# Recurrence of a decoder layer: the spread of Bh, exclusive sum, bonus row and v's shifted sum over the engines

## The chip, the cores and the metric

One core of a Trainium2 chip runs the whole layer as one program. The metric is device time in microseconds, from the first to the last instruction of an execution, and the median of the timed executions is what counts. TensorE (PE) multiplies matrices into PSUM, VectorE (DVE), ScalarE (ACT) and GpSimd (POOL) work on rows of 128 partitions, and SyncE (SP) issues the DMAs of this stage. Each engine runs its own list of instructions in order and waits on semaphores for the others.

## What is computed

The layer norms x, projects it, runs differential attention and an RWKV-7 time mixing side by side, and then an output projection, a mixture of experts and a gated embedding. The change is inside the time mixing only, which the reference defines by a step over all 2048 positions (8 heads of 64):

```python
def step(state, inp):
    r_t, w_t, k_t, v_t, a_t, b_t = inp
    sa = jnp.einsum('bhvk,bhk->bhv', state, a_t)
    state = (state * w_t[:, :, None, :] + sa[..., None] * b_t[:, :, None, :]
             + v_t[..., None] * k_t[:, :, None, :])
    y = jnp.einsum('bhvk,bhk->bhv', state, r_t)
    return state, y
...
r = zr + (token_shift(zr) - zr) * mu_rkv[0]      # k and v likewise
kk = kk * lax.rsqrt(jnp.maximum(jnp.sum(kk * kk, axis=-1, keepdims=True), 1e-24))
y = rwkv7_scan(r, decay, k, v, -kk, kk * a)
y = ((y - mu) * lax.rsqrt(var + GN_EPS)).reshape(B, S, H * N)
bonus = jnp.sum(r * k * r_k.astype(f32), axis=-1, keepdims=True) * v
y = y + bonus.reshape(B, S, H * N)
return (y * g).astype(h.dtype)
```

## The kernel before

The function `phase_rwkv` does the recurrence in 16 tiles of 128 positions, each of two chunks of 64. A step `i` does three things at once, interleaved in each engine's list: the "main" part of tile i, the "prep" part of tile i+1 (buffers with index n), and the "tail" (norm, bonus, gate) of tile i-1. Steps -1, 15 and 16 run only some of them.

The order is written out by hand. `PE_JOBS`, `ACT_EV`, `DVE_EV` and `POOL_EV` name the jobs of each engine in their order; each job ends by adding one to its engine's semaphore, and another engine waits for the count of that job and step. A job that a step leaves out becomes an empty drain that still counts.

Main part, on PE: `G3`, `G1`, `G2` (products of the turned rows), then five levels that fill a triangular inverse T: `Tr` (transposes of T), `Xa`, `Xb`, `TXa`, `TXb`. Between them stand `W`, `MR`, `NN`, `cum`, `S0`, `Y0`, `S1`, `Y`, `D`. ACT copies `Tr`, `X`, `W`, `NN`, `Y0`, `D` out of PSUM; DVE merges `G3` and `TX` into T with a mask (L1579), masks `G1` and `G2` (L1591), and forms the state (L1604, L1608). The last level ends with `X5` (PE, L1767), and then the four jobs `T0` to `T3` (L1813) turn the prepared rows of the next tile, Ah, Rh, Bh and Kh, each into one PSUM bank that ACT copies into `c_cT`. The next step's `G3` waits for the copy of `T3`. A bank is used again when the copy of its last job is done (`bank_of`, `before_in_bank`): `cum` and the `T` jobs alternate between banks 6 and 7, so T2 waits for the copy of T0.

Prep part: PE sums the decays of the tile by a product (`cum`); ACT takes exp of it twice (`P`, `iP`) and copies the sum itself (`cumsb`, L1534); POOL subtracts a tile from it (`ex`, c_cum, L1402) so that it becomes the exclusive sum, and ACT takes exp of that (`Pex`, L1542). POOL adds the shifted halves of r and v (L1409 and job `rkv`), forms `rk`, `rsk`, `Rh`, `b`, `Kh`, and k's sum and `kk0` of the tile after. DVE forms `kp`, `ssk`, `bon` (L1645, the bonus factor by head), `kkn`, `Ah` (L1656), `Bh` (L1657, b times iP) and `V` (v less its mean by head, L1667 to L1671). POOL forms `bv`, the bonus row: v times `bon` (L1455).

Tail: DVE forms y, its squares' sum `s2`, then `yn` (L1673) with POOL's `rsy`; POOL then multiplies and adds four rows (`yo`, ending in `out`).

The helper `mul` records nearly all POOL operations on L1402, and `evac` all ACT copies on L1486, so rows are told apart by their tiles: c_BA on L1657 is Bh, c_AD on L1656 is Ah, c_rkv on L1402 is v's sum.

Of the kernel before, what the change touches and what calls it, by code (L numbers as in the profile page):

```python
# [14 lines left out]
P = 128  # L15
# [1074 lines left out]
class Events:  # L1090
# [14 lines left out]
    def in_order(self, name):  # L1105
# [14 lines left out]
PREP = PREP_JOBS + ("P", "cumsb", "Pex", "sqk", "V", "kp", "ssk", "kkn", "Ah", "Bh", "bon", "T_init", "rkv", "kk0", "rsk", "ex", "b", "Kh", "Rh", "rk", "bv")  # L1120
ACT_EV = ["sqk", "Tr0", "X1a", "X1b", "Wa", "Wb", "Tr1", "X2a", "X2b", "NN0", "NN1", "Tr2", "X3a", "X3b", "P", "cumsb", "T_init", "Y0",
          "Tr3", "X4a", "X4b", "Pex", "sqy", "D", "Tr4", "T0", "T1", "T2", "T3", "TX5a", "TX5b"]
DVE_EV = ["G3a", "G3b", "G1a", "G1b", "G2a", "G2b", "TX1a", "TX1b", "kp", "MR0", "TX2a", "TX2b", "MR1", "ssk", "S0", "TX3a", "TX3b",
          "bon", "kkn", "S1", "Ya", "Yb", "TX4a", "TX4b", "Ah", "Bh", "X5a", "X5b", "s2", "V", "yn"]
POOL_EV = ["rkv", "rk", "rsk", "ex", "Rh", "b", "Kh", "kk0", "rsy", "bv", "out"]
# [92 lines left out]
def phase_rwkv(nc, t, ident, ahead, spent=()):  # L1218
# [5 lines left out]
    with ExitStack() as ctx:  # L1224
# [32 lines left out]
        def owner(name):  # L1257

            ev = {"cum": "cumsb"}.get(name, name)
            return (AC, ev) if ev in AC.at else (DV, ev)  # L1260
# [22 lines left out]
        def _(sp):  # L1283
# [43 lines left out]
            for i in range(TILES):  # L1327
                after(PE, "cum", i - 1)
                after(PO, "ex", i - 1)
                for k, job in enumerate(("G3b", "G1b", "G2b", "Tr0")):  # L1330
                    after(PE, job, i)
                    load_lora(i + 2, k, 0, sig)
                after(DV, "kp", i - 1)
                for k, job in enumerate(("X1a", "X1b", "Wa", "TX1a")):
                    after(PE, job, i)
                    load_third(i + 2, k, 1, z, "zn")
                for k, job in enumerate(("TX1b", "Wb", "Tr1", "X2a")):
                    after(PE, job, i)
                    load_third(i + 2, k, 1, rkv, "zr")
                after(PO, "Kh", i - 1)  # L1340
                for k, job in enumerate(("X2b", "MR1", "TX2b", "NN1")):
                    after(PE, job, i)
                    load_lora(i + 2, k, 1, a)
                for k, job in enumerate(("Tr2", "X3a", "X3b", "S0")):
                    after(PE, job, i)
                    load_third(i + 2, k, 0, z, "zn")
                if i + 1 < TILES:
                    store_ends(i + 1)
                for k, job in enumerate(("TX3a", "TX3b", "Y0", "S1")):
                    after(PE, job, i)  # L1350
# [12 lines left out]
                for k, job in enumerate(("Yb", "TX4a", "TX4b", "D")):
                    after(PE, job, i)
                    load_third(i + 2, k, 2, z, "zn")
                after(PO, "bv", i - 1)
                after(DV, "bon", i - 1)
                after(DV, "V", i - 1)
                for k, job in enumerate(("Tr4", "X5a", "X5b", "T0")):
                    after(PE, job, i)  # L1370
                    load_third(i + 2, k, 2, rkv, "zr")
# [12 lines left out]
        def _(pool):  # L1384
# [5 lines left out]
            def step(i, s, what, j):  # L1390
# [19 lines left out]
                ev("rkv", pool.drain if added else mul(rkv[n][:, v_], rkv[n][:, v_], z[n][:, v_], ALU.add))  # L1410
# [31 lines left out]
                if "tail" in what:  # L1442
# [26 lines left out]
        def _(act):  # L1469
            def step(i, s, what, j):  # L1470
# [48 lines left out]
                x_(2, "b")  # L1519
                narrow_copy(0)  # L1520
# [16 lines left out]
                ev("T_init", lambda: nc.scalar.copy(T[n][:], i64[:].unsqueeze(1).broadcast_to([P, HV, CK])))
                evac("Y0", Y0[:])
# [3 lines left out]
                ev("Pex", lambda: nc.scalar.activation(Pex[:], cumsb[:], ACT.Exp, scale=-DECAY), (PO, "ex"))  # L1542
# [12 lines left out]
        def _(dve):  # L1555
            dve.wait_ge(cs_p, 1)

            def step(i, s, what, j):
# [98 lines left out]
                ev("Bh", lambda: nc.vector.tensor_tensor(Bh[n][:], bb[:], iP[:], ALU.mult), (PO, "b"), (PE, "NN1"))  # L1657
# [19 lines left out]
        def _(pe):  # L1677
            def step(i, s, what, j):
# [131 lines left out]
                def t_(p):  # L1810
# [4 lines left out]
                    job(f"T{p}", make, (DV, "Ah", 0), (DV, "Bh", 0), (PO, "Kh", 0))  # L1815
# [1365 lines left out]
```

## Time and profile before

| | us |
|---|---|
| median of 3 runs | 3139.29 |
| lowest, highest | 3134.44, 3139.68 |
| the profiled execution | 3134.16 |
| its span in the trace | 3132.5 |

In the profiled execution PE is busy 92% of the span, DVE 67%, ACT 52% and POOL 26%. POOL's share is an average: it is near 90% in the recurrence (about 1245 to 1720 us) and far lower elsewhere. Times of rows count from the span's start. In a row of the timeline stand the start, the duration, the engine, the line, the operation with its output and inputs, and in brackets the idle time of the engine before it with what ended it; "issue" means that nothing that the profile shows ended it.

### The profile page before, as it was taken

How to read it: one execution, taken by the hardware profiler on the slowest of the kernel's cores; microseconds unless marked ns; L12 is line 12 of the kernel's file. 1: busy time of each engine (PE TensorE's matmuls, PEld its weight loads, DVE VectorE, ACT ScalarE, POOL GpSimd, SP SyncE). 2: the span in 40 equal slices, each digit the busy share in tenths (PEclk: the TensorE clock that was granted, in tenths of full speed). 3: DMA queues.
4: the chain of work that ended last, by engine and by line, in shares of the span. 5: the costliest groups of instructions: out<-in, count | busy, mean ns of one | idle time of the engine just before them, and what ended most of it. 6: DMA issues, size and time to landing. Idle time of an engine off the chain costs nothing. (4 is left out here: it accounts for less than half of the span.)

```text
span 3132.5 us, 67529 instructions
## 1 busy us (share of the span) xinstructions
PE 2890.2 (92%) x24094; PEld 2360.4 (75%) x24094; DVE 2089.0 (67%) x3043; ACT 1624.3 (52%) x2683; POOL 806.1 (26%) x1027
## 2 busy tenths in 40 slices
PE   6999999998889986899997999799999999998899
PEld 5777887886566664788886888678788788886687
DVE  4444774222677875688884333589999899988675
ACT  3443211000677875455553211278888888887432
POOL 1000231000213324689985000110110100100442
PEclk9999999999899998899998999799999999999999
DMA  5654445654500200244443765645977966884763
GB/s 170 212 192 184 148 149 209 234 195 158 149 6 12 76 7 25 70 101 102 103 99 96 236 219 194 255 176 222 380 298 282 402 252 254 340 328 186 247 217 128
DMA packets 274052, 572.77 MB, mean 183 GB/s; under 512 B 51824, under 2 KB 87792, under 8 KB 265584
## 3 DMA queue, kind: packets, MB, share of 16 engines
q1 hardware_dynamic: 253152, 494.06, 45.8%
q0 software_dynamic: 11552, 41.95, 3.7%
q10 hardware_dynamic: 9072, 33.03, 2.6%
q8 instruction: 178, 2.92, 0.4%
q14 instruction: 98, 0.80, 0.1%
HBM read 418.42 MB, written 150.54 MB: 182 GB/s over the span
## 5 line engine op out<-in xcount | busy, mean ns | idle before, releaser
L627 PE MATMUL p_z<-w_in_part,hn_split 128*128 128x512 f32 x2304 | 536.8, 393 | 4.5 <-DVE w_in_part L431 4.5
L627 PEld LDWEIGHTS p_z<-w_in_part,hn_split 128*128 128x128 f32 x2304 | 433.9, 189 | 95.1 <-issue 4.9
L1908 DVE TENSOR_TENSOR e_w_part<-w_gate_up_sb,e_w_part 128x1024 fp32r<-128x1024 f32 x380 | 451.7, 1223 | 21.9 <-ACT e_w_part L1903 7.3
L1903 ACT CAST e_w_part<-w_gate_up_sb 128x1024 fp32r x380 | 398.2, 1052 | 120.2 <-PE pe_gate L2763 59.7
L2775 PE MATMUL pe_y<-e_w_part,e_hT 128*128 128x512 f32 x1128 | 270.8, 396 | 13.1 <-DVE e_w_part L1908 13.1
L2763 PE MATMUL pe_gate<-e_w_part,e_xT 128*128 128x512 f32 x1128 | 273.2, 398 | 7.7 <-DVE e_w_part L1908 7.7
L2763 PE MATMUL pe_up<-e_w_part,e_xT 128*128 128x512 f32 x1128 | 263.6, 389 | 0.0
L1908 DVE TENSOR_TENSOR e_w_part<-w_down_sb,e_w_part 128x1024 fp32r<-128x1024 f32 x188 | 218.2, 1221 | 60.2 <-ACT e_w_part L1903 59.9
L2775 PEld LDWEIGHTS pe_y<-e_w_part,e_hT 128*128 128x128 f32 x1128 | 210.0, 190 | 55.1 <-DVE e_w_part L1908 13.3
L2763 PEld LDWEIGHTS pe_gate<-e_w_part,e_xT 128*128 128x128 f32 x1128 | 210.9, 190 | 51.7 <-issue 8.1
L2763 PEld LDWEIGHTS pe_up<-e_w_part,e_xT 128*128 128x128 f32 x1128 | 211.7, 188 | 44.0
L2564 POOL COPY e_idx<-row_tokens 128x1 uint32<-128x1 uint32 (+1 forms) x47 | 30.3, 644 | 706.9 <-PE pe_xT L2740 510.3
L1903 ACT CAST e_w_part<-w_down_sb 128x1024 fp32r x188 | 188.2, 1054 | 9.6 <-PE pe_up L2763 6.9
L1915 PE MATMUL pd_out<-d_w_out_part,d_mixT 128*128 128x512 f32 x768 | 188.5, 402 | 3.3 <-DVE d_mixT L1908 3.3
L1024 PE MATMUL p_scores<-kT_all,qT_all 64*128 64x512 f32 (+3 forms) x768 | 176.6, 514 | 15.9 <-DMA qT_all<-s_qT 9.1
L880 ACT ACTIVATE prob<-p_scores,neg_max 128x640 f32<-128x640 f32 (+5 forms) x240 | 176.7, 744 | 18.9 <-DVE neg_max L953 13.2
L1915 PEld LDWEIGHTS pd_out<-d_w_out_part,d_mixT 128*128 128x128 f32 x768 | 144.2, 191 | 35.5 <-issue 3.7
L1915 PE MATMUL pf_gate<-f_w_gate_high,f_hgT 128*128 128x512 f32 x512 | 164.3, 397 | 0.0
L1066 PE MATMUL p_o<-v_all,attnT 128*128 128x128 f32 x1088 | 152.5, 281 | 9.0 <-issue 7.6
L1066 PEld LDWEIGHTS p_o<-v_all,attnT 128*128 128x128 f32 x1088 | 137.8, 196 | 12.1 <-issue 11.8
L1054 PE MATMUL p_attnT<-ident,prob 128*128 128x128 f32 x544 | 93.3, 288 | 43.8 <-DVE prob L983 32.6
L637 PE MATMUL p_l<-lora_in,hnT 128*128 128x288 f32 x512 | 127.0, 406 | 1.9 <-DVE lora_in L483 1.9
(456 smaller groups left out, 5450.7 us busy)
## 6 DMA issues: line engine op xcount, KB each, us to landing
w_gate_up_sb<-in_w_gate_dram SPq DMA_DIRECT2D x32, 2048.0 KB, 13.4
w_gate_up_sb<-in_w_up_dram SPq DMA_DIRECT2D x32, 2048.0 KB, 19.7
w_down_sb<-in_w_down_dram SPq DMA_DIRECT2D x32, 2048.0 KB, 9.4
hn_split<-s_hT SPq DMA_DIRECT2D x48, 1024.0 KB, 5.2
s_y<-e_y ACTq DMA_DIRECT2D x47, 512.0 KB, 6.0
s_hT<-hn_split SPq DMA_DIRECT2D x16, 1024.0 KB, 6.5
s_y<-d_zeros SPq DMA_DIRECT2D x16, 1024.0 KB, 6.4
s_zn<-z_stage SPq DMA_DIRECT2D x48, 256.0 KB, 2.0
```

The costliest lines, as they stand in the source:

```text
L627: last = nc.tensor.matmul(bank, hs[m % 3][:, a, k, :].bitcast(F32R), w_part(c, b)[:, k, :].bitcast(F32R), start=(k == 0 and a == b == 0), ...
L637: last = nc.tensor.matmul(pL[:, 0:R_ALL], hT[i % 2][:, k, 1 - shifted:P + 1 - shifted], wl[:, k, shifted, :], start=(k == 0 and not shifte ...
L880: nc.scalar.activation(prob[g % 2][m][:, EDGE[g][c]:EDGE[g][c + 1]], scores_of(n, W[g][c])[:, m, :], ACT.Exp, bias=nmax[g % 2][:, c, m:m + ...
L1024: return nc.tensor.matmul(out[:, m, a:b], qT[r, h, ROW[g], :], kT[r, h, k0:k0 + (b - a) // P, :], start=True, stop=stop)
L1054: last = nc.tensor.transpose(pT[:, b * P:(b + 1) * P], prob[g % 2][0][:, u * BANK + b * P:u * BANK + (b + 1) * P], ident[:])
L1066: last = nc.tensor.matmul(pO[:], aT[n % 2][:, b * P:(b + 1) * P], v[:, HEAD[g], kb, :], start=(kb == 0), stop=(kb == ROW[g]))
L1903: return nc.scalar.copy(high, src)
L1908: return nc.vector.tensor_tensor(low, src, high, ALU.subtract)
L1915: last = nc.tensor.matmul(out, lhsT(a, k), rhs(b, k), start=(start and k == 0 and n == 0), stop=(stop and k == steps - 1 and n == len(PART ...
L2564: pool.tensor_copy(idx[:], ids[:, bass.ds(i, 1)]).then_inc(idx_ready, 1)
L2763: last = nc.tensor.matmul(bank[:], xT[a][:, g % 4 * 2 + k, :], ring[b][:, g % 4, k * DX:(k + 1) * DX], start=first, stop=final)
L2775: last = nc.tensor.matmul(p_y[:, half, :], hT[a][:, g, :], ring[b][:, g, half * BANK:(half + 1) * BANK], start=first, stop=final)
```

## The change

- `Bh` moves from DVE to POOL, where it stands after `b` (with a drain for it) and before `Kh`. T0 to T3 no longer wait for a DVE event of its own, as `Kh` comes after it.
- The exclusive sum `ex` moves from POOL to DVE, which subtracts straight out of the PSUM bank of `cum`; ACT's copy `cumsb` is gone. ACT's `P` now waits for `ex`, and `Pex` stands directly behind `T_init`.
- The bonus row `bv` moves from POOL to ACT: eight activations of 64 columns, one for each head, with the factor as scale, a step later than before (between `X2b` and `NN0`).
- v's shifted sum moves from POOL (`rkv`) to DVE (`vsum`), behind `ex` and before `S0`.
- `bon` moves on DVE from behind the level-3 fills to between `s2` and the sums for `V`.
- T2 gets the bank of `G3a` and T3 that of T0.

The diff without its lists of waits on SP:

```diff
-ACT_EV = [... "X2b", "NN0", ... "X3b", "P", "cumsb", "T_init", "Y0", "Tr3", "X4a", "X4b", "Pex", "sqy", ...]
+ACT_EV = [... "X2b", "bv", "NN0", ... "X3b", "P", "T_init", "Pex", "Y0", "Tr3", "X4a", "X4b", "sqy", ...]
-DVE_EV = [... "ssk", "S0", "TX3a", "TX3b", "bon", "kkn", ... "Ah", "Bh", "X5a", "X5b", "s2", "V", "yn"]
+DVE_EV = [... "ssk", "ex", "vsum", "S0", "TX3a", "TX3b", "kkn", ... "Ah", "X5a", "X5b", "s2", "bon", "V", "yn"]
-POOL_EV = ["rkv", "rk", "rsk", "ex", "Rh", "b", "Kh", "kk0", "rsy", "bv", "out"]
+POOL_EV = ["rk", "rsk", "Rh", "b", "Bh", "Kh", "kk0", "rsy", "out"]
...
+    if name in ("T2", "T3"):
+        return bank_of("G3a" if name == "T2" else "T0")
...
-                ev("rkv", pool.drain if added else mul(rkv[n][:, v_], rkv[n][:, v_], z[n][:, v_], ALU.add))
...
-                    pool.wait_ge(AC.sem, AC.value("cumsb", i))
-                ev("ex", mul(cumsb[:], cumsb[:], sig[n][:], ALU.subtract))
+                    pool.wait_ge(AC.sem, AC.value("P", i))
...
+                    pool.drain()
                     pool.wait_ge(PE.sem, PE.value("NN1", i))
+                ev("Bh", mul(Bh[n][:], bb[:], iP[:]))
                 ev("Kh", mul(Kh[n][:], kp[:], iP[:]))
...
+                    pool.wait_ge(AC.sem, AC.value("bv", i - 1))
                     pool.tensor_tensor(yo[:], yo[:], bv[n][:], ALU.add)
...
-                ev("bv", lambda: pool.tensor_tensor(heads(bv[n][:]), heads(rkv[n][:, 2 * RW:3 * RW]), bon[:].unsqueeze(2).broadcast_to([P, HV, DH]), ALU.mult))
...
+                def bonus():
+                    for h in range(HV):
+                        c = slice(h * DH, h * DH + DH)
+                        last = nc.scalar.activation(bv[s][:, c], rkv[s][:, 2 * RW + h * DH:2 * RW + h * DH + DH], ACT.Copy, scale=bon[:, h:h + 1])
+                    return last
+                if "main" in what:
+                    act.wait_ge(DV.sem, DV.value("bon", i - 1))
+                    if "tail" in what:
+                        act.wait_ge(PO.sem, PO.value("out", i - 1))
+                ev("bv", bonus)
...
-                    act.wait_ge(PE.sem, PE.value("cum", i))
+                    act.wait_ge(DV.sem, DV.value("ex", i))
-                    act.wait_ge(DV.sem, DV.value("Bh", i - 1)) if not (isinstance(i, int) and i < 0) else None
...
-                ev("cumsb", lambda: nc.scalar.copy(cumsb[:], bank("cum")))
+                ev("Pex", lambda: nc.scalar.activation(Pex[:], cumsb[:], ACT.Exp, scale=-DECAY), (DV, "ex"))
...
+                ev("ex", lambda: nc.vector.tensor_tensor(cumsb[:], bank("cum"), sig[n][:], ALU.subtract), (PE, "cum"))
+                if "prep" in what:
+                    dve.wait_ge(z_in[n], nth(i + 1, j, 1) * Z_IN + Z_IN)
+                    dve.sem_inc(passed, 1)
+                ev("vsum", dve.drain if not started else lambda: nc.vector.tensor_tensor(rkv[n][:, 2 * RW:3 * RW], rkv[n][:, 2 * RW:3 * RW], z[n][:, 2 * RW:3 * RW], ALU.add))
...
-                ev("Bh", lambda: nc.vector.tensor_tensor(Bh[n][:], bb[:], iP[:], ALU.mult), (PO, "b"), (PE, "NN1"))
...
+                ev("bon", lambda: nc.vector.tensor_reduce(bon[:], heads(rk[:]), AX.X, ALU.add), (PO, "rk"), *(((AC, "bv"),) if started else ()))
...
-                    job(f"T{p}", make, (DV, "Ah", 0), (DV, "Bh", 0), (PO, "Kh", 0))
+                    job(f"T{p}", make, (DV, "Ah", 0), (PO, "Kh", 0))
```

## Rows read from the trace of the kernel before

**Rows 1.** Busy time by stretch: length, PE, PEld, DVE, ACT, POOL, clock, DMA
```profile
1453.80:1480.20 26.40, 25.13 (x749) 22.32 (x746) 22.62 (x41) 15.24 (x33) 24.07 (x17) 1.00 0.41 101
...
1641.90:1667.30 25.40, 25.08 (x752) 22.35 (x749) 21.16 (x41) 15.23 (x33) 20.84 (x15) 1.00 0.42 107
```
**Rows 2.** Waits of PE, 1245 to 1725: us in total, times, longest
```profile
PE p_ring L1813 <- issue: 11.9, 13, 1.2
...
PE p_ring L1813 <- ACT c_cT L1486: 4.4, 14, 0.3
```
**Rows 3.** Timeline of PE, one steady step: X5, T0, T2, next X1
```profile
1475.02 0.97 PE L1767 MATMUL p_ring<-c_T,c_BA 64*64 64x64 f32 x32
1476.94 0.30 PE L1813 MATMUL p_ring<-ident,c_AD 128*128 128x128 f32 x1 [0.95 <-issue]
...
1478.32 0.33 PE L1813 MATMUL p_ring<-ident,c_AD 128*128 128x128 f32 x1 [0.31 <-ACT c_cT L1486]
...
1483.38 0.80 PE L1767 MATMUL p_ring<-c_T,c_BA 64*64 64x64 f32 x26
```
**Rows 4.** Timeline of PE, last step with a prep part: X5 and T0
```profile
1663.06 0.97 PE L1767 MATMUL p_ring<-c_T,c_BA 64*64 64x64 f32 x32
1663.96 0.33 PE L1813 MATMUL p_ring<-ident,c_AD 128*128 128x128 f32 x1
```
**Rows 5.** Timeline of DVE, the steady step of rows 3: Ah and Bh
```profile
1474.00 1.17 DVE L1656 SCALAR_TENSOR_TENSOR c_AD<-c_kkn,c_Pex 128x512 f32<-128x512 f32 x1
1475.09 1.75 DVE L1657 TENSOR_TENSOR c_BA<-c_b,c_invP 128x512 f32<-128x512 f32 x1
```
**Rows 6.** Timeline of DVE, the step of rows 4, from Bh to the next masking
```profile
1663.04 0.68 DVE L1657 TENSOR_TENSOR c_BA<-c_b,c_invP 128x512 f32<-128x512 f32 x1
1663.90 0.78 DVE L1587 COPY_PREDICATED c_one_plus_X<-c_levels,p_ring 128x256 f32<-128x256 int32 x2 [0.18 <-PE p_ring L1767]
...
1665.43 0.69 DVE L1667 TENSOR_REDUCE c_s<-c_rkv 128x8 f32<-128x512 f32 x1
...
1667.24 0.69 DVE L1673 TENSOR_TENSOR c_y<-c_y,c_rsy 128x512 f32<-128x512 f32 x1
1668.03 0.78 DVE L1579 COPY_PREDICATED c_T<-c_levels,p_ring 128x256 f32<-128x256 int32 x2
1669.09 1.29 DVE L1591 TENSOR_TENSOR c_BA<-p_ring,c_maskC 128x512 f32<-128x512 f32 x2 [0.28 <-PE p_ring L1754]
```
**Rows 7.** Timeline of POOL, the steady step: Kh, k's sum, rsy
```profile
1473.35 1.27 POOL L1402 TENSOR_TENSOR c_Kh<-c_kp,c_invP 128x512 f32<-128x512 f32 x1
1474.58 1.71 POOL L1435 TENSOR_TENSOR c_rkv<-c_rkv,c_z 128x512 f32<-128x512 f32 x1
...
1478.43 1.65 POOL L1402 TENSOR_TENSOR c_rsy<-c_s,c_consts 128x8 f32<-128x8 f32 x1 [0.45 <-DVE c_s L1664]
```
**Rows 8.** Groups by shape, 1290 to 1670: busy us, mean ns, idle before
```profile
L1402 POOL TENSOR_TENSOR c_rkv<-c_rkv,c_z 128x512 f32<-128x512 f32 x14 | 22.3, 1594 | 0.0
...
L1402 POOL TENSOR_TENSOR c_cum<-c_cum,c_sig 128x512 f32<-128x512 f32 x14 | 17.8, 1273 | 7.2 <-ACT c_cum L1534 7.2
...
L1455 POOL TENSOR_TENSOR c_bv<-c_rkv,c_bon 128x512 f32<-128x512 f32 x13 | 13.6, 1043 | 2.6 <-issue 2.3 <-DVE c_AR L1591 0.2
```
**Rows 9.** Timeline of DVE, the steady step: S0 and the level-3 fills
```profile
1467.33 0.43 DVE L1604 TENSOR_TENSOR c_Stmp<-p_ring,c_NN 128x256 f32<-128x256 f32 x1 [1.15 <-PE p_ring L1800]
...
1468.17 0.78 DVE L1579 COPY_PREDICATED c_T<-c_levels,p_ring 128x256 f32<-128x256 int32 x2
```
**Rows 10.** Timeline of PE, the steady step: Tr3, the next user of these fills
```profile
1470.45 0.65 PE L1761 MATMUL p_ring<-ident,c_T 128*128 128x128 f32 x4
```
**Rows 11.** Timeline of ACT, the steady step: the copies of NN and of Tr2
```profile
1464.32 0.65 ACT L1486 COPY c_NN<-p_ring 128x256 f32<-128x256 f32 x2 [2.16 <-PE p_ring L1790]
1465.87 0.59 ACT L1486 COPY c_TP<-p_ring 128x512 f32<-128x512 f32 x1 [0.90 <-PE p_ring L1761]
```
**Rows 12.** Groups of ACT by shape, whole span: small activations scaled by a column
```profile
L907 ACT ACTIVATE o_over_den<-p_o,inv_denominator 128x128 f32<-128x128 f32 x64 | 23.8, 372 | 16.2 <-POOL o_stage L868 9.0 <-PE p_o L1066 5.9
```

More of the change, by code:

```diff
@@ L1119 @@
 TAIL = ("Wa", "Wb", "MR0", "MR1", "NN0", "NN1", "Y0", "S0", "S1", "Ya", "Yb", "sqy", "s2", "yn", "ysum", "rsy", "out")
[L1120 to L1124, printed above, removed]
-POOL_EV = ["rkv", "rk", "rsk", "ex", "Rh", "b", "Kh", "kk0", "rsy", "bv", "out"]
+PREP = PREP_JOBS + ("P", "Pex", "sqk", "V", "kp", "ssk", "kkn", "Ah", "Bh", "bon", "T_init", "vsum", "kk0", "rsk", "ex", "b", "Kh", "Rh", "rk")
+ACT_EV = ["sqk", "Tr0", "X1a", "X1b", "Wa", "Wb", "Tr1", "X2a", "X2b", "bv", "NN0", "NN1", "Tr2", "X3a", "X3b", "P", "T_init", "Pex", "Y0",
+          "Tr3", "X4a", "X4b", "sqy", "D", "Tr4", "T0", "T1", "T2", "T3", "TX5a", "TX5b"]
+DVE_EV = ["G3a", "G3b", "G1a", "G1b", "G2a", "G2b", "TX1a", "TX1b", "kp", "MR0", "TX2a", "TX2b", "MR1", "ssk", "ex", "vsum", "S0", "TX3a", "TX3b",
+          "kkn", "S1", "Ya", "Yb", "TX4a", "TX4b", "Ah", "X5a", "X5b", "s2", "bon", "V", "yn"]
+POOL_EV = ["rk", "rsk", "Rh", "b", "Bh", "Kh", "kk0", "rsy", "out"]
 MAIN_JOBS = [n for n in PE_JOBS if n not in PREP_JOBS]
@@ L1257, in owner @@
         def owner(name):
-            ev = {"cum": "cumsb"}.get(name, name)
+            ev = {"cum": "P"}.get(name, name)
             return (AC, ev) if ev in AC.at else (DV, ev)
@@ L1328, in _ @@
                 after(PE, "cum", i - 1)
-                after(PO, "ex", i - 1)
+                after(DV, "ex", i - 1)
                 for k, job in enumerate(("G3b", "G1b", "G2b", "Tr0")):
@@ L1365, in _ @@
                     load_third(i + 2, k, 2, z, "zn")
-                after(PO, "bv", i - 1)
-                after(DV, "bon", i - 1)
+                after(AC, "bv", i)
                 after(DV, "V", i - 1)
@@ L1450, in step @@
                     pool.drain()
+                    pool.wait_ge(AC.sem, AC.value("bv", i - 1))
                     pool.tensor_tensor(yo[:], yo[:], bv[n][:], ALU.add)
                     pool.drain()
-                if real:
-                    pool.wait_ge(DV.sem, DV.value("bon", i))
-                ev("bv", lambda: pool.tensor_tensor(heads(bv[n][:]), heads(rkv[n][:, 2 * RW:3 * RW]), bon[:].unsqueeze(2).broadcast_to([P, HV, DH]), ALU.mult))
                 ev("out", mul(yo[:], yo[:], g[n][:]))
@@ L1541, in step @@
                 x_(4, "b")
-                ev("Pex", lambda: nc.scalar.activation(Pex[:], cumsb[:], ACT.Exp, scale=-DECAY), (PO, "ex"))
                 ev("sqy", lambda: nc.scalar.activation(sq[:], y[:], ACT.Square), (DV, "Yb"))
@@ L1644, in step @@
                     fill_T(f"TX3{f}", 3, f)
-                ev("bon", lambda: nc.vector.tensor_reduce(bon[:], heads(rk[:]), AX.X, ALU.add), (PO, "rk"))
                 ev("kkn", lambda: nc.vector.tensor_tensor(heads(kkn[:]), heads(kk0[:]), rsk[:].unsqueeze(2).broadcast_to([P, HV, DH]), ALU.mult),
@@ L1664, in step @@
                 ev("s2", lambda: nc.vector.tensor_scalar(s2[:], s2[:], 1.0 / DH, GN_EPS, ALU.mult, ALU.add))
+                ev("bon", lambda: nc.vector.tensor_reduce(bon[:], heads(rk[:]), AX.X, ALU.add), (PO, "rk"), *(((AC, "bv"),) if started else ()))
                 if "prep" in what:
-                    dve.wait_ge(PO.sem, PO.value("rkv", i))
                     nc.vector.tensor_reduce(s1[:], heads(rkv[n][:, 2 * RW:3 * RW]), AX.X, ALU.add)
```

## Prediction

> **What bounds the kernel now.** I first cut the recurrence into its steps and asked each stretch what is busy [rows 1]. A steady step takes 26.4 us. PE is busy for 25.13 of them and POOL for 24.07, so two engines are nearly full, and the third, DVE, has 3.8 us free. The last step with a prep part, in which POOL does less (20.84 us), takes 25.4 us. That step is a free experiment, used below. The waits of PE over the stage come next [rows 2]: two waits stand out, both at the transposes T0 to T3. One of 11.9 us in 13 steps (0.92 each) has no releaser that the view names, the other of 4.4 us in 14 (0.31 each) is for ACT's copy.
>
> The timelines name the first. T0 may start when Ah, Bh and Kh are done. In the steady step Kh ended at 1474.62 [rows 7], Ah at 1475.17 and Bh at 1476.84 [rows 5]; T0 began at 1476.94 [rows 3]. So Bh is the last. It took 1.75 us, while in the last step the same instruction took 0.68 [rows 6]. The difference is POOL: k's sum ran there from 1474.58 to 1476.29 [rows 7], and Bh ended 0.55 behind it, as if the two had taken turns. In the last step, with POOL idle, T0 began 0.90 us behind the start of X5 [rows 4], against 1.92 in the steady step [rows 3]. The second wait is T2's: it needs the bank out of which ACT is still copying T0.
>
> The length of a step that matters for both is that from the start of X5 to the next step's X1, since X1 to X5 is a chain of PE, ACT and DVE that the change leaves as it is. It is 8.36 us in the steady step [rows 3]. In the last step the masked product ends at 1670.38 [rows 6] and X1 needs it, so there it is about 7.37 with 0.05 for the signal.
>
> **The change part by part.** *Bh away from DVE, T2's bank.* Both waits of PE go, as long as Kh is in time: 0.92 and 0.31 in each of 13 steps, 12.0 and 4.0 us, 16.0 in all [rows 2]. What is late next is DVE's end of the step.
>
> *bon into DVE's last stretch.* The last step shows this chain without contention [rows 6]: level-5 fills 0.84 behind X5's start, s1's sum at 1665.43, yn from 1667.24 to 1667.93, G3's fills at 1668.03 after 0.10 of slack, masking at 1669.09 after 0.28 of it, its end at 1670.38. bon is a sum of the shape of s1's, 0.69 us, and successive rows of DVE overlap by some 0.09, so it adds 0.60 before yn. Then yn ends at 1668.53, the fills start at 1668.50 and take 0.67, and the masking ends at 1670.46. With the signal, X5 to X1 is 7.45 us. Without bon, PE alone would give 8.36 - 0.95 - 0.31 = 7.10. So bon gives back 0.35 us a step, and the gain is 0.88 in a step with the mean wait of 0.92: 13 times 0.88, 11.4 us. The last step loses 0.08.
>
> *ex and vsum on DVE.* ex is one pass over 512 columns out of PSUM; two such maskings take 1.29 [rows 6], so 0.65. vsum has the form of Bh: 0.68 if POOL leaves it alone, 1.75 if not [rows 5, 6]. Together 1.3 to 2.4 us. They stand where DVE sat idle for 1.15 us before S0 [rows 9]; so S0 and the level-3 fills come 0.2 to 1.25 later. These fills ended at 1468.95 [rows 9], and Tr3 needs them at 1470.45 [rows 10]: 1.5 us of room, in which PE works on Y0. Cost nothing; I take the low end, since POOL is in rsk there, an operation on 8 columns like rsy, beside which the reductions and V of DVE keep their 0.69. With the room gone it would be up to 1.25 us a step. kkn, behind the fills, gains bon's 0.60.
>
> The Trainium skill (SBUF — State Buffer, "SBUF: two separate sides") says that a DVE operation with two SBUF inputs and a GpSimd operation that reads SBUF exclude each other for a whole instruction. By it ex, with one input in PSUM, stays at 0.65, and vsum and Ah can still be held. Bh's 1.75 against 0.68 agrees [rows 5, 6]; no row shows vsum.
>
> *P waits for ex.* Behind P on ACT stand iP, T_init, Pex and Y0's copy, and POOL's Rh waits for iP. ex starts where the idle 1.15 us began, at 1466.2, and ends at 1466.9. At worst P is late by ex's own 0.65, and ACT drops a 512-column copy (0.59 for that of Tr2 [rows 11]) right behind it. Cost nothing; up to 0.65 if DVE comes late.
>
> *bv on ACT.* Eight activations of 64 columns. From above, 0.372 each, the row for 128 columns with a scale from a column [rows 12]: 3.0 us. From below, one pass over the same 512 columns, 0.59 [rows 11]. I take 2.6, near the upper row. It stands where ACT was idle for 2.16 us before NN's copies, and after these 0.90 more was free before Tr2's [rows 11]. So 3.06 us of room; cost nothing, even at the upper end, and up to 0.4 if its two waits hold it. They are for bon and `out` of the step before, both done by then. Behind it are only these copies.
>
> *POOL.* It loses v's sum, ex and bv, 1.59 + 1.27 + 1.04 = 3.9 us [rows 8]. It gains Bh: 1.27 as Kh, 1.71 where DVE holds it, as k's sum [rows 7], and a drain, some 0.15. Net 2.0 to 2.5 less of 24.07. But Bh stands ahead of Kh. Kh was 1.30 us ahead of the time at which T0 could start (X5 + 0.90 = 1475.92); Bh with its drain takes 1.4 to 1.9 of that. Against it, b waits for kkn, which comes 0.6 earlier, and for Rh, ahead of which ex (1.27) is gone. So Kh ends at 1474.62 + 1.4 - 0.6 = 1475.4, 0.5 ahead. Cost nothing; without this cover 0.1 to 0.6 a step.
>
> *SP.* Its list of loads is the same; the changed waits (ex, bv, bon) are for events that come before those loads' other waits. Nothing. *Steps -1 and 0* have no tail; I count them at nothing, with one ex of 1.27 us [rows 8] either way.
>
> **Sum.** 11.4 - 0.1 = 11.3 us off. The profiled execution took 3134.16 (span 3132.5): 3122.9. The median of the three runs, 3139.29, is 5.1 above it, the lowest run 0.3 above. A median after can lie at either, 3123 or 3128; I say **3124**, nearer to the working.
>
> **The rivals.** *A, full gain (0.15).* bon finds slack that I did not see and both PE waits go whole: 16.0 + 0.3 for T2 in the last step, 3118. For it: PE is busy 25.13 of 26.4 us, so 25.1 is its floor. Against it: DVE has only 0.10 and 0.28 of slack in the last step [rows 6].
>
> *B, T0 held by Kh instead of Bh (0.14).* The change then does not free T0; only T2's 4.0 us go, less nothing for bon, which T0's wait hides: 3130. It needs Kh 1.0 later than I reckon. For it: Bh now stands ahead of Kh on an engine that is nearly full. Against: 3.9 us leave that engine.
>
> *C, POOL late at rsy, slower (0.11).* yn needs POOL's rsy, which stands behind Bh, Kh, k's sum and kk0. Now POOL is free 0.45 us before rsy starts [rows 7], at 1477.98, 2.96 behind X5. If kkn came no earlier and Bh cost 1.85, it would be free at X5 + 4.8; rsy's 1.65 and yn's 0.69 end at X5 + 7.15, where DVE alone would be done at X5 + 5.47. Then X5 to X1 is 9.13 instead of 8.36: 0.77 times 13, 10 us slower, 3144. It begins to cost where POOL is free after X5 + 3.1 and turns to a loss after X5 + 4.0. With kkn 0.6 and Rh up to 1.27 earlier I reckon X5 + 2.5 to 3.0, so it should not decide.
>
> The Trainium skill (GPSIMD Engine Reference, "4.1 Engine selection") says to put elementwise work on VectorE, since GpSimd takes about twice as long for two inputs. The rows agree on the ratio, 1.27 to 0.68 [rows 6, 7]; by that rule the move of Bh loses, which is rival C or B.
>
> **How the numbers follow.** Forecast 0.60, A 0.15, B 0.14, C 0.11. A measurement tells about 0.2% (6 us) from no change. The forecast (0.36%) and A are faster by more, but for 0.06 where ex, vsum or bv shows through by 0.4 us a step; B (0.13%) is the same; C (0.3%) slower, but for 0.02 of smaller cost. So faster 0.69, same 0.22, slower 0.09. The range reaches from below A, 3114, over the forecast on either base and B on the median's base, to 3135; outside lie C and the edges of A, under 0.2.
>
> **What would show it.** Right: steps of about 25.5 us, T0 0.9 behind X5's start, no wait for a copy at T2, G3's fills straight behind yn, S0 at most 1 us later, POOL near 21.7 us a step. Wrong: T0 waiting for Kh (B); yn waiting for rsy, with POOL never idle (C); NN's copies late behind bv; Tr3 waiting for DVE.

## The result, and the profile after

The changed kernel takes 3114.2 us (median of 6 runs, 3102.0 to 3118.1) against 3136.5 before: a ratio of 0.992, with a 95% interval of 0.990 to 0.9939. In a second set of runs it took 3116.1 against 3134.7 (0.9943, 0.9925 to 0.9961). So it is 18 to 25 us faster by the two ratios (12 to 31 over both intervals), where 11 were forecast for the working and 3124 for the time.

The profiled execution of the changed kernel took 3114.62 us with a span of 3112.9; before, the span was 3132.5. The difference of 19.6 lies in few places. From the start to the first `yn` (the normalization at the end of a step, which the tables use as a step's mark) 0.5 us were lost. The 13 steps between the first 14 `yn` went from 349.5 to 334.8, 14.7 off. From there to the first matmul of `pd_out` 1.1 were lost. The routing stage, which the change does not touch, from the last matmul of `pd_out` to the first of `pe_gate`, went from 79.2 to 72.7, 6.5 off. The rest differs by 0.1.

First the steady step after. Busy time by stretch, with the columns of [rows 1]:

```profile
1447.88:1473.20 25.32, 25.05 (x753) 22.40 (x748) 20.75 (x43) 16.51 (x40) 20.66 (x15) 1.00 0.44 109
1473.20:1498.50 25.30, 25.03 (x751) 22.39 (x746) 20.86 (x42) 16.30 (x40) 20.66 (x15) 1.00 0.41 104
```

The step is 25.3 us instead of 26.4. PE is busy for as long as before and has 0.3 us left. POOL fell by 3.4 us, DVE by 1.8, though DVE took over more operations than it gave up: what it lost is time in which POOL held it (Ah, for one, takes 0.73 us instead of 1.17).

The waits of PE (total, times, longest) from 1245 to 1725, to be laid beside [rows 2]:

```profile
PE p_ring L1823 <- POOL c_Kh L1403: 9.4, 1, 9.4
PE p_ring L1800 <- issue: 3.8, 6, 0.9
...
PE p_ring L1777 <- DVE c_BA L1598: 2.6, 10, 0.3
```

Both waits of [rows 2] are gone, and the one for Kh that is left is the single one of the step that fills the pipeline. New is the last: X1 waits for DVE's masked product, 0.26 us in a step.

PE in one steady step, as [rows 3]: X5, T0, T3 (which follows T1 and T2 without a wait), and the next X1:

```profile
1493.77 0.97 PE L1777 MATMUL p_ring<-c_T,c_BA 64*64 64x64 f32 x32
1494.68 0.33 PE L1823 MATMUL p_ring<-ident,c_AD 128*128 128x128 f32 x1
...
1496.08 0.33 PE L1823 MATMUL p_ring<-ident,c_AD 128*128 128x128 f32 x1
...
1501.12 0.80 PE L1777 MATMUL p_ring<-c_T,c_BA 64*64 64x64 f32 x26 [0.26 <-DVE c_BA L1598]
```

T0 starts 0.91 behind X5 instead of 1.92, and X1 7.35 behind it instead of 8.36.

DVE's end of that step, as [rows 5, 6]:

```profile
1492.86 0.73 DVE L1667 SCALAR_TENSOR_TENSOR c_AD<-c_kkn,c_Pex 128x512 f32<-128x512 f32 x1
1494.61 0.78 DVE L1594 COPY_PREDICATED c_one_plus_X<-c_levels,p_ring 128x256 f32<-128x256 int32 x2 [1.02 <-PE p_ring L1777]
1495.29 0.68 DVE L1672 TENSOR_REDUCE c_s<-c_sq 128x8 f32<-128x512 f32 x1
1496.04 0.17 DVE L1674 TENSOR_SCALAR c_s<-c_s 128x8 f32<-128x8 f32 x1
1496.23 0.69 DVE L1675 TENSOR_REDUCE c_bon<-c_rkp 128x8 f32<-128x512 f32 x1
1496.84 0.68 DVE L1677 TENSOR_REDUCE c_s<-c_rkv 128x8 f32<-128x512 f32 x1
1497.59 0.17 DVE L1679 TENSOR_SCALAR c_s<-c_s 128x8 f32<-128x8 f32 x1
1497.91 0.69 DVE L1681 TENSOR_TENSOR c_V<-c_rkv,c_s 128x512 f32<-128x512 f32 x1
1498.52 0.68 DVE L1683 TENSOR_TENSOR c_y<-c_y,c_rsy 128x512 f32<-128x512 f32 x1
```

From the level-5 fills on the view names no idle time: DVE ends the step. Ahead of them it now idles 1.02 us.

In the middle of the step, v's sum on DVE:

```profile
1485.32 0.68 DVE L1653 TENSOR_TENSOR c_rkv<-c_rkv,c_z 128x512 f32<-128x512 f32 x1
```

POOL, as [rows 7]: Kh, behind Bh, ends 1.64 us ahead of T0's start, and rsy follows kk0 at once and is done before `yn`:

```profile
1490.53 1.27 POOL L1403 TENSOR_TENSOR c_BA<-c_b,c_invP 128x512 f32<-128x512 f32 x1 [0.23 <-issue]
1491.77 1.27 POOL L1403 TENSOR_TENSOR c_Kh<-c_kp,c_invP 128x512 f32<-128x512 f32 x1
...
1494.86 1.29 POOL L1403 TENSOR_TENSOR c_kk<-c_rkv,c_k_k 128x512 f32<-128x512 f32 x1
1496.29 1.65 POOL L1403 TENSOR_TENSOR c_rsy<-c_s,c_consts 128x8 f32<-128x8 f32 x1
```

ACT: the bonus row takes 2.02 us and still leaves 0.25 before NN's copies, where [rows 11] had 2.16:

```profile
1480.92 2.02 ACT L1522 ACTIVATE c_bv<-c_rkv,c_bon 128x64 f32<-128x64 f32 x8
1483.18 0.65 ACT L1485 COPY c_NN<-p_ring 128x256 f32<-128x256 f32 x2 [0.25 <-PE p_ring L1800]
```

The routing stage, its 64 matmuls `pr_ids`, first before and then after:

```profile
2011.43 13.92 PE L2320 MATMUL pr_ids<-w_gate_up_sb 128*128 128x64 f32 x64 [2.70 <-DVEq L2441]
```

```profile
1999.06 7.36 PE L2330 MATMUL pr_ids<-w_gate_up_sb 128*128 128x64 f32 x64
```

A stretch of each within these matmuls, in the same order, with the columns of [rows 1]:

```profile
2015.00:2020.00 5.00, 5.00 (x25) 5.00 (x25) 3.99 (x24) 0.00 (x0) 0.00 (x0) 0.50 0.02 7
```

```profile
2000.00:2005.00 5.00, 5.00 (x47) 5.00 (x47) 4.38 (x22) 0.00 (x0) 0.00 (x0) 1.00 0.33 132
```

Before, TensorE idled for 2.70 us and then ran them at a granted clock of 0.50, 1.2 GHz. After, it did not idle just ahead of them, and ran them at 1.00, 2.4 GHz. That is the 6.5 us. An idle time is still there, but further ahead, where less work follows: the twelve matmuls behind it take 4.61 us, in part at 0.50, where they took 3.01 before:

```profile
1993.77 4.61 PE L1925 MATMUL pr_pl<-r_w_pl_part,r_pT 128*128 128x512 f32 x12 [2.33 <-POOL r_pT L2245]
```

### The profile page after: what moved, and what is told of

Same layout as the page of the kernel before. It is cut to its first block and busy times, and to the rows that moved or that the text cites. A ratio compares the mean times of both kernels' runs of the same rounds, so it can differ in the third digit from the quotient of the medians.

```text
span 3112.9 us, 67604 instructions
## 1 busy us (share of the span) xinstructions
PE 2883.8 (93%) x24094; PEld 2357.0 (76%) x24094; DVE 2066.5 (66%) x3058; ACT 1643.2 (53%) x2795; POOL 755.9 (24%) x996
## 5 line engine op out<-in xcount | busy, mean ns | idle before, releaser
L2785 PEld LDWEIGHTS pe_y<-e_w_part,e_hT 128*128 128x128 f32 x1128 | 209.5, 189 | 55.4 <-DVE e_w_part L1918 13.8
L880 ACT ACTIVATE prob<-p_scores,neg_max 128x640 f32<-128x640 f32 (+5 forms) x240 | 176.7, 744 | 19.1 <-DVE neg_max L953 13.2
```

Of the source, the lines that this page charges most:

```text
L880: nc.scalar.activation(prob[g % 2][m][:, EDGE[g][c]:EDGE[g][c + 1]], scores_of(n, W[g][c])[:, m, :], ACT.Exp, bias=nmax[g % 2][:, c, m:m + ...
L2785: last = nc.tensor.matmul(p_y[:, half, :], hT[a][:, g, :], ring[b][:, g, half * BANK:(half + 1) * BANK], start=first, stop=final)
```

## The experiments

Theories. *One*, the prediction's: T0's wait for Bh (which POOL held on DVE) and T2's wait for its bank go, and bon in DVE's last stretch gives a part back. *Two*, a rival: what paid is the lighter POOL, not the place of Bh. *Three*, for what lies beyond the recurrence: TensorE's clock in the routing stage.

All runs in one table. A ratio is against the kernel before in the same set of runs. "13 steps" is the time between the first and the 14th `yn` of the profiled execution; X5 to X1 is that of the steady steps in the middle; pr_ids is its time in us.

| kernel | median us | ratio (95%) | 13 steps | X5 to X1 | pr_ids |
|---|---|---|---|---|---|
| before | 3134.7 to 3137.9 | 1 | 349.5 | 8.36 to 8.57 | 13.9 |
| changed | 3114.2 | 0.992 (0.990 to 0.9939) | 334.8 | 7.34 | 7.4 |
| changed_again | 3116.1 | 0.9943 (0.9925 to 0.9961) | 337.4 | 7.34 | 7.4 |
| banks_only | 3131.0 | 0.9988 (0.9974 to 1.0003) | 346.7 | 8.22 to 8.32 | 13.9 |
| old_banks | 3120.2 | 0.9942 (0.9922 to 0.9963) | 338.9 | 7.37 | 13.4 |
| Bh_on_vector | 3123.2 | 0.9958 (0.9944 to 0.9973) | 342.6 | 7.90 | 13.2 |
| Bh_on_pool_alone | 3142.8 | 1.0023 (1.0008 to 1.0038) | 354.1 | 8.62 to 8.93 | 13.7 |
| vsum_on_pool | 3120.7 | 0.9949 (0.9931 to 0.9967) | 336.4 | 7.56 to 7.69 | 13.7 |
| bv_on_pool | 3117.1 | 0.9936 (0.9914 to 0.9958) | 337.6 | 7.71 to 7.79 | 12.8 |
| bon_behind_s1 | 3111.4 | 0.9925 (0.9901 to 0.995) | 331.4 | 7.02 to 7.14 | 7.4 |
| bon_behind_s1_again | 3112.9 | 0.9926 (0.9906 to 0.9947) | 334.2 | 7.02 to 7.13 | 7.4 |
| tail_short | 3119.2 | 0.9946 (0.9925 to 0.9966) | 339.5 | 7.61 to 7.94 | 7.4 |
| kept_busy | 3132.2 | 0.9986 (0.9975 to 0.9998) | 352.7 | 8.33 to 8.56 | 7.3 |

Two profiles of the same recurrence differ by 2.6 to 3.2 us in the 13 steps. The steady steps agree to 0.1; the difference is in PE's stalls for which the view names no releaser ("issue", up to 1.3 us each), six to eleven in the 13 steps. So single steps are compared rather than sums.

**The two banks alone, and the change without them.**

```diff
 def bank_of(name):
     if name == "Tr4":
         return bank_of("TX4a")
+    if name in ("T2", "T3"):
+        return bank_of("G3a" if name == "T2" else "T0")
```

> The kernel before with nothing changed but the banks of T2 and T3. The working of the prediction: PE's wait at T2 (0.31 us a step) goes, so the recurrence is 13 times 0.31, 4.0 us shorter, if DVE's slack in the next step's start (0.33 us ahead of G3's fills, 0.12 ahead of the masks) holds that much; about 3132. Rival, DVE is next at once: 0.1 to 0.2 us a step, 1 to 3 us. In either case T0 still starts 1.9 us behind X5. A difference beyond this, if the 64 pr_ids matmuls of the routing stage take 7.4 us instead of 13.9, is TensorE's clock there and not the banks.

The wait at T2 was gone, but T0 started 2.12 behind X5 in the steady steps and these took 26.4 to 26.5 us, as before. The rival had the size (the 2.8 us of the sum lie in the steps with stalls and at the start), but not the mechanism, DVE next at once: T0 to X1 took 6.1 to 6.2 us, as in bon_behind_s1 below, where X1 waits for nothing. What T2 gave came back ahead of it. T0 still waited for Bh, 1.15 us instead of the 0.95 of [rows 3], and X4 to X5 grew from 3.9 to between 4.0 and 4.2:

```profile
1471.52 0.30 PE L1815 MATMUL p_ring<-ident,c_AD 128*128 128x128 f32 x1 [1.15 <-issue]
```

> The changed kernel with T2 and T3 in the two old banks again, so that T2 waits for ACT's copy of T0. Theory one, the terms add up as in the prediction: 0.31 us a step, 4 us longer over the 13 steps. Theory two, DVE ends the step: X1 waits 0.26 us for the masked product in the changed kernel, so of T2's 0.31 us only some 0.05 shows, 1 us over the 13 steps, X5 to X1 is 7.4 us, and X1's wait for the masks disappears.

Theory two was right. PE's waits of old_banks, from 1318 to 1668:

```profile
PE p_ring L1821 <- ACT c_cT L1483: 4.1, 13, 0.3
PE p_ring L1797 <- issue: 3.3, 4, 1.3
PE p_ring L1798 <- issue: 1.9, 2, 1.1
```

T2 waits its 0.31 us again in every step, 4.1 in all, and X1's wait for the masks has vanished. X5 to X1 is 7.37 instead of 7.34: the bank's wait costs 0.03 us a step, because DVE's end of the step hides the rest. In the steady steps the bank was worth nothing in the kernel before and 0.03 us in the changed one.

**Bh: back on VectorE, and alone on POOL.**

```diff
-                ev("Bh", mul(Bh[n][:], bb[:], iP[:]))
...
+                ev("Bh", lambda: nc.vector.tensor_tensor(Bh[n][:], bb[:], iP[:], ALU.mult), (PO, "b"), (PE, "NN1"))
```

> The changed kernel with Bh back on VectorE behind Ah; all else of the change stays. Theory one, Bh's place on VectorE was the wait (held by POOL's k sum to 1.75 us): T0 waits for it again, 0.3 to 0.9 us a step, 4 to 12 us slower than the changed kernel. Theory two, POOL's lighter load was what paid: VectorE idles 1.02 us ahead of the level-5 fills, Bh takes 0.68 and fits into it, and the time stays within 2 us of the changed kernel.

Theory one: T0 started 1.60 behind X5 and X5 to X1 was 7.90, 0.56 us a step more; the 13 steps took 5.2 to 7.8 us more than in the two profiles of the changed kernel. DVE and POOL of that kernel:

```profile
1488.85 0.72 DVE L1666 SCALAR_TENSOR_TENSOR c_AD<-c_kkn,c_Pex 128x512 f32<-128x512 f32 x1
1489.49 1.75 DVE L1667 TENSOR_TENSOR c_BA<-c_b,c_invP 128x512 f32<-128x512 f32 x1
1491.17 0.77 DVE L1593 COPY_PREDICATED c_one_plus_X<-c_levels,p_ring 128x256 f32<-128x256 int32 x2
```

```profile
1487.74 1.28 POOL L1434 TENSOR_TENSOR c_rkv<-c_rkv,c_z 128x512 f32<-128x512 f32 x1
1489.16 1.54 POOL L1403 TENSOR_TENSOR c_kk<-c_rkv,c_k_k 128x512 f32<-128x512 f32 x1
```

Bh takes 1.75 us again, though POOL has v's sum, ex and bv less to do, 3.9 us a step [rows 8]. This time it is kk0 that holds it: kk0 ends at 1490.70 and Bh 0.54 later. A lighter POOL only changed which operation is in the way.

> The kernel before with Bh alone moved to POOL, so that POOL still has v's sum, ex and bv. Theory one, the move pays by itself: X5 to X1 goes from 8.36 to 7.44 us, 13 times 0.92, 12 us faster than before. Theory two, POOL must be unloaded for it (the slower rival of the prediction): POOL comes free 1.4 us later, 3.9 us behind X5, rsy and yn end at X5 + 6.25 and X1 comes at X5 + 8.2, so 0.1 to 0.2 us a step, 2 us, or slower than before if kkn comes later too; yn then waits for POOL's rsy.

Here theory two was right, and by more than it said. X5 to X1 was 0.26 to 0.36 us longer than before, where 0.1 to 0.2 shorter or a little longer was expected, and X4 to X5 grew as well, from 3.9 to between 4.1 and 4.7: the steady steps took 27.2 to 27.4 us. The first line is from PE's waits, the second from DVE's, 1318 to 1668:

```profile
PE p_ring L1813 <- POOL c_Kh L1402: 7.3, 10, 0.9
```

```profile
DVE c_y L1673 <- POOL c_rsy L1402: 9.3, 12, 0.8
```

T0 waits for Kh instead of Bh, and `yn` for rsy. That is rival C of the prediction with B in front of it. So the parts need one another: Bh on a full POOL is slower than before by 7 us, the lighter POOL with Bh on DVE gives 13, both give 18 to 25, of which some 6.5 are the routing stage's (`pr_ids` at 13.2 and 7.4 us). By the 13 steps alone, against 349.5, Bh on a full POOL loses 5, the lighter POOL gives 7 and both give 12 to 15.

**v's sum, and the bonus row, back on POOL.**

```diff
+                ev("vsum", pool.drain if added else mul(rkv[n][:, v_], rkv[n][:, v_], z[n][:, v_], ALU.add))
...
                 ev("rk", mul(rk[:], rk[:], r_k[:]))
...
-                ev("vsum", dve.drain if not started else lambda: nc.vector.tensor_tensor(rkv[n][:, 2 * RW:3 * RW], rkv[n][:, 2 * RW:3 * RW], z[n][:, 2 * RW:3 * RW], ALU.add))
```

> The changed kernel with v's sum back on POOL, ahead of rk; ex and bv stay where the change put them. POOL gets 1.6 to 1.75 us a step back. Theory one, this relief is not needed: POOL idles 0.63 us a step ahead of each of kp's product, Rh, and b, the delay is used up there, yn does not wait for rsy, and the 13 steps take 334.8 us as in the changed kernel, within 2. Theory two, POOL must be unloaded by all three: what is left of the delay, up to 1.1 us, reaches Kh and rsy, T0 waits for Kh or yn for rsy, 0.3 to 1 us a step, 4 to 13 us slower than the changed kernel.

```diff
-                ev("bv", bonus)
...
                 ev("rsy", mul(rsy[:], s2[:], cst[:, 2, :], ALU.pow))
...
+                ev("bv", lambda: pool.tensor_tensor(heads(bv[n][:]), heads(rkv[n][:, 2 * RW:3 * RW]), bon[:].unsqueeze(2).broadcast_to([P, HV, DH]), ALU.mult))
                 ev("out", mul(yo[:], yo[:], g[n][:]))
```

> The changed kernel with the bonus row's product (bv) back on POOL behind yo's last sum; ex and v's sum stay on VectorE. POOL gets 1.04 us and a drain a step back. Theory one, not needed: used up in POOL's waits ahead of kp's product, Rh and b; 13 steps of 334.8 us in all, within 2. Theory two, needed: up to 0.6 us a step, 8 us slower than the changed kernel, with yn waiting for rsy.

Theory one was right that Kh stays in time (T0 at 0.91) and that `yn` does not wait for rsy, and vsum_on_pool's 336.4 us lie within its 2 us; but the steady steps took 25.5 to 25.7 us and 25.7 to 25.8 instead of 25.3, for a reason that neither theory has. POOL and DVE of vsum_on_pool show where:

```profile
1495.77 1.27 POOL L1403 TENSOR_TENSOR c_kk<-c_rkv,c_k_k 128x512 f32<-128x512 f32 x1
```

```profile
1495.73 0.67 DVE L1669 TENSOR_REDUCE c_s<-c_sq 128x8 f32<-128x512 f32 x1
1496.48 0.59 DVE L1671 TENSOR_SCALAR c_s<-c_s 128x8 f32<-128x8 f32 x1
1496.99 0.67 DVE L1672 TENSOR_REDUCE c_bon<-c_rkp 128x8 f32<-128x512 f32 x1
```

The scaling of s2, 8 columns that took 0.17 us in the changed kernel, takes 0.59 here (0.75 in bv_on_pool), and ends when kk0 ends. It stands in the stretch that ends the step. In the changed kernel kk0 ends 0.1 us behind the scaling's start. The steps of the two kernels bear it out: where kk0 ends 2.4 us behind X5 the scaling takes 0.17 and X5 to X1, without a stall, 7.34 (7.25 in bv_on_pool); in the steady steps where it ends 2.75 to 2.99 behind X5 the scaling takes 0.51 to 0.75 and X5 to X1 7.56 to 7.80. Each of the two moves is worth 0.2 to 0.5 us in a steady step that way; the intervals of the ratios do not tell it from nothing.

**bon out of the last stretch.**

```diff
                 state(1)
+                ev("bon", lambda: nc.vector.tensor_reduce(bon[:], heads(rk[:]), AX.X, ALU.add), (PO, "rk"), *(((AC, "bv"),) if started else ()))
...
                 ev("s2", lambda: nc.vector.tensor_scalar(s2[:], s2[:], 1.0 / DH, GN_EPS, ALU.mult, ALU.add))
-                ev("bon", lambda: nc.vector.tensor_reduce(bon[:], heads(rk[:]), AX.X, ALU.add), (PO, "rk"), *(((AC, "bv"),) if started else ()))
```

> The changed kernel with the bonus row's sum (bon) moved out of DVE's last stretch to behind S1, where DVE idles 0.89 us in each step. The working of the prediction: bon in the tail is the term that is given back. X1 waited 0.26 us a step for the masked product; with bon gone X5 to X1 is 7.10 us instead of 7.35, 13 times 0.26 is 3.4 us, about 3111, and X1 waits for nothing. Rival, PE's own work or POOL's rsy sets the end anyway: 0 to 1 us, and yn or X1 waits for another.

> The kernel with bon behind S1 once more, for a second profile. Theory one: the 13 steps take 331 to 334 us (stalls without a releaser differ by up to 2.6 us between two profiles of the changed kernel), 3 us less than the changed kernel's 334.8 to 337.4, and the median is 2 to 5 us below the changed kernel's 3114 to 3116. As to the routing stage: if pr_ids takes 7.4 us again, it comes with this recurrence's end; if 13 to 14, it is a state of the execution.

Theory one: steps of 25.0 and 25.1 us, X5 to X1 of 7.02 and 7.13, no wait for the masks. PE of bon_behind_s1, X5 and the next X1:

```profile
1512.13 0.97 PE L1777 MATMUL p_ring<-c_T,c_BA 64*64 64x64 f32 x32
...
1519.15 0.80 PE L1777 MATMUL p_ring<-c_T,c_BA 64*64 64x64 f32 x26
```

bon in the tail costs 0.2 to 0.3 us a step; over 13 steps, first profile against first and second against second, 3.5 and 3.2 us, little more than two profiles of one kernel differ by. The medians, 3111.4 and 3112.9, are the lowest of all; the intervals overlap those of the changed kernel, so that it beats it is shown by the steps, not by the medians.

```diff
                 ev("Ah", ...
+                if "prep" in what:
+                    nc.vector.tensor_reduce(s1[:], heads(rkv[n][:, 2 * RW:3 * RW]), AX.X, ALU.add)
+                    dve.drain()
+                    nc.vector.tensor_scalar(s1[:], s1[:], 1.0 / DH, None, ALU.mult)
+                    dve.drain()
                 for f in AB:
                     add_to_one(f)
```

> The kernel with bon behind S1, and with s1's sum and its scaling moved from DVE's last stretch to behind Ah, where DVE idled 1.02 us a step. Theory one, PE ends the step there: X5 to X1 stays at 7.02 to 7.14 us and the 13 steps at 331.4 us, within 1. Theory two, DVE still had a share: the steps of 25.1 us become 25.0, 1 us less, no more. If the sum does not fit (0.69 and the scaling's 0.3), the level-5 fills come late by up to 0.1 us, and rsy on POOL then sets yn.

Both theories failed, and what was named as a danger came, at a price that was not foreseen: the steps took 25.6 and 25.9 us. DVE of tail_short:

```profile
1487.29 0.49 DVE L1672 TENSOR_SCALAR c_s<-c_s 128x8 f32<-128x8 f32 x1
1488.04 0.78 DVE L1594 COPY_PREDICATED c_one_plus_X<-c_levels,p_ring 128x256 f32<-128x256 int32 x2 [0.26 <-PE p_ring L1777]
1488.72 0.66 DVE L1678 TENSOR_REDUCE c_s<-c_sq 128x8 f32<-128x512 f32 x1
1489.46 0.17 DVE L1680 TENSOR_SCALAR c_s<-c_s 128x8 f32<-128x8 f32 x1
1489.57 0.69 DVE L1681 TENSOR_TENSOR c_V<-c_rkv,c_s 128x512 f32<-128x512 f32 x1
1491.80 0.69 DVE L1683 TENSOR_TENSOR c_y<-c_y,c_rsy 128x512 f32<-128x512 f32 x1 [1.54 <-POOL c_rsy L1403]
```

The fills come 0.4 us later behind X5 than with bon behind S1 (1.25 against 0.84), and V now runs as rsy starts: rsy takes 2.05 us instead of 1.65, and `yn` waits 1.54 for it. The stretch of DVE that was taken out had been covering POOL's rsy, which in bon_behind_s1 already ended only 0.03 us ahead of `yn`.

**The routing stage.**

> The changed kernel once more, for a second profile of it. In the profiles so far the recurrence's 13 steps explain 14.7 of the 19.6 us; 6.5 lie in the routing stage, where the 64 pr_ids matmuls took 7.4 us (TensorE at 2.4 GHz) in the changed kernel and 13.9 (1.2 GHz) before. Theory one, that is a state of the execution, not of the change: this profile may show either, and the 13 steps take 334.8 again, within 1 us. Theory two, the change brings it: pr_ids takes 7.4 us again, with the split of the ninth tile on POOL late by 2 us ahead of it.

pr_ids took 7.36 us again; the whole stage took 69.4 us, 3.3 less than in the first profile; 3.2 of that lie ahead of `pr_rank`, and why is open. Over all 13 profiles the pattern of pr_ids is strict. It turns on the order of two operations 6 to 8 us earlier. POOL and DVE of changed_again, and below them POOL and DVE before:

```profile
1986.94 2.21 POOL L2245 TENSOR_TENSOR r_pT<-w_gate_up_sb,r_pT 128x256 fp32r<-128x256 f32 x1 [3.40 <-ACT w_gate_up_sb L2261]
```

```profile
1986.27 2.29 DVE L2337 TENSOR_TENSOR w_gate_up_sb<-r_block_f,r_iota 128x2048 f32<-128x2048 f32 x1
```

```profile
2004.19 0.72 POOL L2235 TENSOR_TENSOR r_pT<-w_gate_up_sb,r_pT 128x256 fp32r<-128x256 f32 x1 [3.79 <-ACT w_gate_up_sb L2251]
```

```profile
2005.11 2.29 DVE L2327 TENSOR_TENSOR w_gate_up_sb<-r_block_f,r_iota 128x2048 f32<-128x2048 f32 x1
```

Where DVE's comparison starts first, POOL's split of a tile takes 2.2 to 2.8 us (4.4 for two in the first profile). The ninth tile's matmuls come late by that, fill the time in which PE would idle ahead of pr_ids, and pr_ids runs at 2.4 GHz; PE idles some 2 us ahead of those matmuls instead. Where the split starts first it takes 0.72, PE is done early, idles 2.7 to 3.3 us, and pr_ids runs near 1.2 GHz. The comparison came 13.8 to 14.1 us behind `pr_rank` in the five profiles with 7.4 us, and 14.6 to 16.1 in the eight others (the filled one among them). Each operation of DVE's chain there that meets one of POOL's splits is 0.3 to 0.6 us longer. Less than 1 us decides over 6.5.

> The kernel before with 14 matmuls of 128x128, whose result nobody reads, on TensorE between the table's rows and the pr_ids matmuls, where it idled 2.7 us for VectorE. Theory one, the idle time is what drops the granted clock for pr_ids: with it filled the 64 matmuls take 7.4 us instead of 13.9, and the kernel is up to 6.5 us faster than before, 3130, with the recurrence as before. Theory two, the clock drops for another cause: pr_ids takes 13 to 14 us and the time is that of before, or 1 to 2 us longer.

```diff
             table_rows()
+            for _ in range(14):
+                nc.tensor.matmul(ps_i[:, 3 * P:4 * P], ident[:], ident[:], start=True, stop=True)
```

Theory one, as to the cause. PE of kept_busy:

```profile
2011.57 3.39 PE L2318 MATMUL pr_ids<-ident 128*128 128x128 f32 x28
2014.80 7.28 PE L2322 MATMUL pr_ids<-w_gate_up_sb 128*128 128x64 f32 x64
```

With the idle time filled, and the split still ahead of the comparison, pr_ids takes 7.28 us in the kernel before, and the stage 72.5 instead of 79.2. The median is 2.5 us lower and the ratio's middle 4.4 (0.6 to 7.8), so the 6.7 of the profile arrive in part or whole.

## Why the prediction was right or wrong

**Right.** T0 was held by Bh, and Bh by POOL; with it gone T0 starts 0.91 behind X5 (0.90 was said). G3's fills stand straight behind `yn`. ex and vsum are hidden, and vsum took 0.68, the low end. bv is hidden at 2.02 us, below the 2.6 taken. Kh was ahead by 1.64, not 0.5, with POOL at 20.66 and not 21.7. Rival C was real, and Bh_on_pool_alone is it; the unloading of POOL kept it away. By the Trainium skill (GPSIMD Engine Reference, "4.1 Engine selection") Bh belonged on VectorE. The rows decide otherwise: 0.68 us alone, but 1.75 in each step in which POOL runs beside it, and 0.56 us a step lost.

**Wrong: the size, 11.3 us.** Two steps of the sum failed. The larger one: it adds up the recurrence alone and so puts every stage behind it at nothing, without a reason; the routing stage gave 6.5 us (below). The smaller one: the term "0.88 in a step, 13 times" was mis-sized. X5 to X1 fell from 8.56 in the mean of 13 steps (8.07 to 9.35) to 7.40 (7.34 to 7.76), 1.17 a step and 15.1 in all; between the `yn`, whose place behind X5 shifts too, it is 14.7. Three of these steps before, of 9.25 to 9.35, and two after, of 7.61 and 7.76, hold a stall of PE besides. Without these five X5 to X1 fell from 8.35 to 7.345, 1.00 a step, 13.0 us. The tail with bon took 7.345, not 7.45, which is 1.4 of the 1.6 by which that exceeds 11.4; the rest is the correction to T0's mean wait (0.03 a step), which a step length of 8.36 did not need. The other 2.1 us are those stalls, and that the change took them away is not shown: two profiles of one recurrence differ by more.

**Right for a wrong reason: the parts.** I added 0.92 for T0 and 0.31 for T2 and took 0.35 off for bon. They are no sum but three chains, of which the latest counts: PE alone 7.02 (7.10 was said), PE with T2's bank 7.37, DVE with bon 7.34. Taking out the bank alone gave nothing, putting it back 0.03, and bon cost 0.2 to 0.3 only because the bank's wait was gone.

**Missed: the routing stage.** 6.5 of the 19.6 us came from a stage that the sum took as untouched. Its code is; its time hangs on an order within 1 us and on TensorE's clock behind an idle time. Recurrence and routing, 14.7 and 6.5 less the 1.6 lost between them and at the start, make the 19.6 us of the profiles, within the 18 to 25 of the runs. The range reached down to 3114, for rival A; A's number (3118) is nearer, but its mechanism, slack for bon, is not there: X1 waits 0.26 us.

**Open.** Why the comparison comes first in the changed kernel, in bon_behind_s1 and in tail_short, and not in the seven other kernels, whose routing code is the same, is not settled: three kernels' profiles agree each time, but what in the recurrence sets it was not found. Nor was it found what PE waits for in the stalls. The traces do show where they stand: counting all of PE's instructions in a trace, weight loads and its sequencer's too, all 110 stalls without a releaser in the 13 steps of the 13 profiles (T0's wait for Bh left out) come at a count that leaves 193 to 195 when divided by 256, often at the same count in kernel after kernel; at one of them (30401) they last 0.49 to 1.34 us. So they belong to the place in PE's list and not to the recurrence's waits.

## What to carry to other kernels

Where several waits end at one point, write the chains down and take the latest: a term that is removed is worth only its distance to the next chain, and a relief counts only once its neighbour is moved too. Ask of an operation on VectorE not only how long it takes but what GpSimd runs beside it: the same product took 0.68 or 1.75 us, and an 8-column scaling 0.17 or 0.75. Take the base of a per-step gain from the steps without a stall, keep the stalls in a sum of their own, and look for stages behind the change in which TensorE idles just ahead of a burst.

## What the hardware showed that was not expected

- A DVE operation on 8 columns is held by a POOL product as a large one is: s2's scaling took 0.17 us where kk0 ended 0.1 behind its start, 0.59 and 0.75 where kk0 ran on. The sum over 512 columns ahead of it, running beside the same kk0, kept its 0.67. The Trainium skill (SBUF — State Buffer, "SBUF: two separate sides") says that whichever starts first keeps the shared ports for its whole instruction. These rows agree, also the other way round, where DVE's 2.29 us comparison held a 0.72 us split on POOL to 2.21. Beside rsy, an operation of 8 columns that takes POOL 1.65 us, they do not: the second scaling of the changed kernel's step (1497.59) kept its 0.17 us, and V before (1479.37) its 0.69, both while rsy was running.
- 2.70 us without a matmul ahead of `pr_ids` were followed by 13.92 us at a granted clock of 0.50; 3.39 us of matmuls that nobody reads in their place by 7.28 us. In the changed kernel 2.33 us of idle time ahead of the ninth tile were followed by 4.61 us for twelve matmuls instead of 3.01; 1.93 us in tail_short by 3.01.
- Eight activations of 64 columns took 2.02 us, 0.25 each, where the nearest row before had 0.372 for 128 columns.
